# Where the dense groups of an attention step stand among its scores, the turn of P and the value products

**Trace summary.** The page is one execution under the profiler, slowest core; times in us unless marked ns, Lnnn a source line. Parts: engine busy times, 40 slices in busy tenths (PEclk is TensorE's granted clock), DMA queues, the critical chain, the costliest instruction groups (busy, mean ns, idle before and its releaser), DMA issues.

```text
span 2335.2 us, 29579 instructions; the slowest of 8 cores (2305.2 to 2335.2 us)
## 1 busy us (share of the span) xinstructions
PE 2059.0 (88%) x11704; PEld 1003.6 (43%) x11704; DVE 978.1 (42%) x1855; ACT 835.5 (36%) x1591; POOL 197.7 (8%) x398
## 2 busy tenths in 40 slices
PE   0887888978999999999899899888999889998598
PEld 0443443433444444444455444444454444554243
DVE  0252554442343434332055426645266452764342
ACT  1342433331232323232445344543445434443311
POOL 2101121220010101000000010001000010000100
PEclk7898999989999999999965599988999889999799
DMA  9997768798482828241522053316534255333442
GB/s 172 188 185 173 197 163 190 181 187 131 130 153 72 145 72 143 68 168 65 205 92 64 26 216 113 132 58 212 198 125 144 82 201 183 121 110 123 169 142 84
DMA packets 68546, 326.11 MB, mean 140 GB/s; under 512 B 8636, under 2 KB 8638, under 8 KB 50136
## 3 DMA queue, kind: packets, MB, share of 16 engines
q1 hardware_dynamic: 59672, 247.67, 31.1%
q0 software_dynamic: 8736, 76.55, 20.9%
HBM read 357.72 MB, written 68.70 MB: 183 GB/s over the span
## 4 chain that ended last, share of the span: by engine, by line
PE 70%; DMA 15%; ACT 5%; DVE 5%; issue 2%; POOL 1%; SPq 1%; DVEq 0%; ACTq 0%
PE ps L627 34%; PE ps L661 19%; DMA x<-x 6%; PE ps L700 4%; DMA nb<-bias_t 4%; PE ps L710 4%; PE ps L682 3%; DMA x<-xa 2%; ACT hT L811 2%; PE ps L620 2%; PE ps L725 1%; DMA grow<-brow 1%; DVE z L1078 1%; DMA nbias<-nb 1%; DVE PT L1086 1%
## 5 line engine op out<-in xcount | busy, mean ns | idle before, releaser
L627 PE MATMUL ps<-hT,slot 128*128 128x512 bf16 x4704 | 1070.1, 386 | 43.5 <-DVE th L1017 14.1
L627 PEld LDWEIGHTS ps<-hT,slot 128*128 128x128 bf16 x4704 | 453.3, 99 | 613.1 <-issue 65.2
L661 PE MATMUL ps<-slot,act 128*128 128x512 bf16 x1904 | 442.0, 389 | 16.4 <-DVE act L1010 16.4
L877 ACT ACTIVATE P<-z,stats 128x640 bf16<-128x640 f32 x256 | 211.8, 827 | 364.0 <-DVE stats L1078 288.0
L661 PEld LDWEIGHTS ps<-slot,act 128*128 128x128 bf16 x1904 | 184.3, 100 | 241.2 <-issue 25.5
L1078 DVE CUSTOM_DVE_ANT_0 z<-ps,bias 128x640 f32<-128x640 f32 x256 | 210.1, 821 | 115.5 <-PE ps L700 105.6
L859 ACT ACTIVATE th<-ps 128x512 f32<-128x512 f32 x198 | 117.0, 592 | 346.8 <-PE ps L627 345.7
L1017 DVE SCALAR_TENSOR_TENSOR th<-th,ps 128x512 f32<-128x512 f32 x198 | 135.8, 686 | 248.7 <-ACT th L859 248.7
L1050 DVE TENSOR_TENSOR tres<-ps,G 128x512 f32<-128x512 f32 x144 | 99.1, 691 | 300.0 <-ACT junk L849 238.4
L849 ACT ACTIVATE junk<-ps 128x512 bf16<-128x512 f32 x144 | 85.9, 597 | 279.3 <-PE ps L661 277.4
L1086 DVE COPY PT<-ps 128x640 bf16<-128x640 bf16 x256 | 124.7, 487 | 137.8 <-PE ps L710 137.6
(11 more groups left out here) (70 smaller groups left out, 1179.5 us busy)
## 6 DMA issues: line engine op xcount, KB each, us to landing
slot<-wbf SPq DMA_DIRECT2D x96, 1024.0 KB, 5.4
x<-x SPq DMA_DIRECT2D x148, 512.0 KB, 4.8
slot<-wunits POOLq DMA_DIRECT2D x41, 1024.0 KB, 14.0
wbf<-wunits POOLq DMA_DIRECT2D x23, 1024.0 KB, 12.4
x<-xa SPq DMA_DIRECT2D x40, 512.0 KB, 11.8
bias<-nbias SPq DMA_DIRECT2D x64, 320.0 KB, 3.1
out<-x SPq DMA_DIRECT2D x16, 512.0 KB, 2.7
slot<-wunits POOLq DMA_DIRECT2D x10, 768.0 KB, 57.3
```

The source lines that it names most:

```text
L627: ins = e.matmul(ps[:, bank, :], lhsT=W[:, kc, c0:c0 + 128], rhs=self.hT[:, kc, :], start=(kc == 0), stop=(kc == KC - 1))
L661: ins = e.matmul(ps[:, bank, :], lhsT=lhsT, rhs=W[:, j - j0, :], start=(j == 0), stop=(j == last - 1))
L877: e.activation(out=self.P[:, i % 3, :], in_=self.z[:, i % 2, :], func=AF.Exp, bias=self.st(96 + i % 3), scale=-1.0, accum_out=self.st(104 ...
```

**Timings so far.**

| | before |
|---|---|
| time, median of 3 runs | 2346.48 us (2334.29 to 2612.01) |
| the profiled execution's own time | 2337.0 us |
| its span, slowest core (of 8: 2305.2 to 2335.2) | 2335.2 us |
| busy: PE / DVE / ACT / POOL | 2059.0 / 978.1 / 835.5 / 197.7 us |
| mean granted TensorE clock of that core | 0.909 |
| chain that ended last: PE / DMA / ACT / DVE | 70% / 15% / 5% / 5% |

**Task.**

```python
scores = jnp.einsum("bqhd,bkhd->bhqk", qc, kb).astype(jnp.float32) + bias[None]
scores = jnp.where(valid[None, None, None, :], scores, NEG_INF)
p = jax.nn.softmax(scores, axis=-1).astype(vb.dtype)
return jnp.einsum("bhqk,bkhd->bqhd", p, vb)
...
# the FFN, which follows the mixer
g, u = jnp.split(h @ w_gate_up, 2, axis=-1)
return (jax.nn.silu(g) * u) @ w_down
```

**Modification.** The slice of `beside` that a step gets is now called `now` and is cut in two: its first half, rounded up, stays between `S` and `T`, and the rest goes between `T` and `pv`. Nothing else is edited; every engine follows the new `ORDER`.

```diff
@@ def heads_items(t, beside):
     for i in range(n + 5):
         if i < n:
             o.append(("S", t, i))
-        o += beside[len(beside) * i // n:len(beside) * (i + 1) // n]
+        now = beside[len(beside) * i // n:len(beside) * (i + 1) // n]
+        half = (len(now) + 1) // 2
+        o += now[:half]
         if 2 <= i < n + 2:
             o.append(("T", t, i - 2))
+        o += now[half:]
         if 3 <= i < n + 3:
             o.append(("pv", t, i - 3))
```

**Effect.** The edit hardly moved the run time (+0.36%).

| | before | after |
|---|---|---|
| time, median of 14 runs each | 2347.47 us (2334.29 to 2612.18) | 2352.3 us (2347.54 to 2359.52) |
| ratio of the times, 95% interval | | 1.0036 [1.0021, 1.0052] |
| the profiled execution's own time | 2337.0 us | 2353.8 us |
| its span, slowest core (of 8) | 2335.2 us (2305.2 to 2335.2) | 2352.0 us (2323.0 to 2352.0) |
| busy PE / DVE / ACT / POOL | 2059.0 / 978.1 / 835.5 / 197.7 us | 2064.9 / 977.4 / 835.7 / 198.4 us |

The kernel is slower by 0.36%, which is 0.0036 x 2347.5 = 8.4 us (4.9 to 12.2 us by the interval).

The account below looks back on a forecast made before the run. The prediction took TensorE to bound the attention steps. One added wait of 2.4 us in each of tiles 2 and 3, about +4.8 us on 2337 to 2346 us, was given as 2345 us, range 2334 to 2362.

Parts of the forecast that it names:

- Which steps hold two items: Attention steps: 12 steps in each of tiles 2 and 3 hold two items, none in tiles 1 and 4.
- The wait in step 47: Step 47, tiles 2 and 3: T directly behind the fourth tr waits 2.4 us for ScalarE's copy of hT.
- The price of that wait: Step 47: a fourth wait of 2.4 us in each of tiles 2 and 3, about +4.8 us, nothing given back.
- The base and the number: Whole kernel: about +4.8 us on 2337 to 2346 us, 0.2%, predicted as 2345 us, no change within 2%.
- These steps gain and lose nothing: Other cut steps of tiles 2 and 3: TensorE's sum stays the same; three second items without matmuls move nothing there.
- The strongest way to the other side: Tiles 2 and 3: lower clock, half of roughly 400 us a third slower, near 2410 us; slower by over 2%, chance 0.03.

**Why the prediction was right in its mechanism and wrong in its size.**

**The main cause.** The change made the kernel 8.4 us slower (ratio 1.0036, 95% interval [1.0021, 1.0052]). In tiles 2 and 3 one of the 64 steps, step 47, holds a group of transposes of the next tile's rows (tr) and the first down-projection group (m2, 11 matmuls). The change put the m2 behind T, the transposes of P. T and tr share one PSUM bank, and T now waits 2.39 us for ScalarE to empty it, in each of the two tiles; the m2 used to cover this. With only that step cut, the traces show 6.9 of the 7.2 us that the whole change adds from the first T on; with all steps cut but that one, they show none.

**Which steps hold two items: right.** The prediction counted 12 steps in each of tiles 2 and 3 and none in tiles 1 and 4. The attention steps of tile 4, from its first T to its last, take 188.4 us before and 188.6 us after.

**The wait in step 47: right.** In steps 44 to 46 a T stood right behind a tr before, and waited for ScalarE's copy of that tr to hT. The prediction foretold a fourth such wait, of 2.4 us. The trace shows 2.39 us, and these waits go from 7.1 us in three to 9.5 us in four in each tile. That the bank makes this wait, and not the order of ScalarE's queue, was argued from the code at that point. It is now shown: with tr in another bank T follows tr without a wait, while ScalarE has yet to copy what that tr wrote. The Trainium skill, "PSUM — Partial Sum Buffer", in the section "PSUM bank collisions raise a hardware error", says that access to PSUM has to be guarded by bank and quadrant (by bank is its simple version), not by address. This kernel guards by bank. No run here tests that rule: a tr fills the whole bank, so a guard by address would make T wait as well, and no kernel ran without a guard.

**The price of that wait: mis-sized, the first step that failed.** The prediction priced it at the wait alone, 2.4 us a tile and 4.8 us in all. It measured 3.6 us a tile, 7.2 us in all (the steps from 43 to 47 take 23.8 in place of 20.2 us, mean of 8 cores and two tiles). Missing was above all the clock. Behind the first of the waits the granted clock is at its lower level (1.2 GHz), and with the fourth wait it stayed there longer: 20.5 in place of 17.1 us on the slowest cores. On these the step grew by 3.32 us: 2.39 us of waiting, 0.22 us for the end of the tr, which the m2 had overlapped, 0.21 us in a slower T and 0.50 us in a slower m2. No run parts the wait from the clock, but the cores of the two traces do: where the lower stretch lasts 17.1 us in both, the steps from 43 to 47 take 20.4 to 20.6 us before (11 cases) and 22.7 us after (2 cases), 2.2 us more, which is about the wait; where it lasts 20.5 us, 14 cases and all of them after, they take 23.7 to 24.2 us. The Trainium skill, "TensorE: Matmul & The Clock Gate", section "What's actually happening", says that half rate is the default and that activity lifts it. The trace agrees with the second part: the stretch of step 47 has a granted clock of 0.63 before and 0.53 after, and the busy one behind it has 1.00 in both.

**The base and the number: the second step that failed.** The text added 4.8 us to 2337 to 2346 us, which gives 2342 to 2351 us, and then named 2345 us. This lies below the median of before (2346.48 us in the first three runs, 2347.47 us in fourteen), so the number, taken at its word, foretold a small gain, against the small loss that the sum had found. The 4.8 us added to the median then known would have given 2351.3 us. That the measured 2352.3 us lies inside the range of 2334 to 2362 us says little, since a range of 28 us is over three times the effect. A single profiled execution, here 2337.0 us, is a poor base: the part of the kernel that the change doesn't touch differs by 30 us between the cores of one run.

**"These steps gain and lose nothing": right in the sum, wrong in detail.** This was said of the other cut steps, and the prediction took the items without matmuls for harmless in them. In step 58 such an item, a residual update, comes first in the slice, so that the cut left T right behind the scores; it waits 1.26 us for VectorE's copy out of the same bank. The last steps give 1.0 us back. With all steps cut but step 47, the part from the first T on takes 1142.0 us against 1142.4 us.

**The strongest way to the other side** was a lower clock over a longer part of the tiles, to 2410 us. The lower stretch grew, but by 3.4 us on the slowest cores, and the clock was back at full within the step.

**What to carry to other kernels.**

Where a group moves past another in an in-order engine, look at what it stood in front of: a dense group between two users of one buffer is what hides the emptying of that buffer. Count slices by what they do on the engine that sets the pace, since an item without matmuls hides nothing. Where a row of waits has one releaser and the waiter shares its buffer with it, move the sharer before shuffling the order: here one edit of a bank took the kernel before to a ratio of 0.9882, some 28 us less, while the order was worth 7 us.

**What the runs showed of the hardware.**

Over a row of waits of only 2.3 to 2.4 us, with some 2.5 us of short transposes and scores between each, the granted clock was at its lower level for 13.7 to 17.1 us with three waits and for 17.1 to 20.5 us with four; with the waits gone it stayed at 1.00 over the same work. So three waits of 7.1 us in total cost more than 7.1 us: without them the steps from 43 to 47 took 7.9 in place of 20.2 us, and some 5.2 of these 12.3 us are work that no longer runs at the lower level. At the lower level the 8 transposes of a tr took 1.04 us, at the full level 0.62 us, and the 11 matmuls of an m2 took 4.53 us mostly at the lower level against 2.54 us. In four of the six traces, those of the experiments, the granted clock of the four cores of die 0 also stood at 0.81, for 3 to 8 us at a time.
